# Placing the 128 blocks of each weight tile in DRAM with a step of four blocks from partition to partition

### What does this kernel compute?

```python
D_MODEL, SEQ, DEPTH, FFN_HIDDEN = 1024, 256, 1, 2816
def reference(x, c, ada_w, ada_b, ...):
    c_act = jax.nn.silu(c)
    mod = c_act @ ada_w[i] + ada_b[i]                      # ada_w: 1024 x 6144
    sh_m, sc_m, g_m, sh_f, sc_f, g_f = jnp.split(mod, 6, axis=-1)
    h = modulate(rms_norm(x, norm_mix_w[i]), sh_m, sc_m)
    y = nsa_mixer(h, nsa_w_in[j], nsa_cmp_pos[j], nsa_cmp_w1[j], nsa_cmp_w2[j], nsa_qk_norm[j], nsa_w_out[j])
    x = x + g_m[:, None, :] * y
    h = modulate(rms_norm(x, norm_ffn_w[i]), sh_f, sc_f)
    x = x + g_f[:, None, :] * swiglu(h, ffn_w_gate[i], ffn_w_up[i], ffn_w_down[i])
    return x
```

### What was edited?

`QUAD` becomes 32. It is used in two places, in the load and in the host's layout, so both follow: partition p = 4a + b at place 32b + a becomes p = 32a + b at place 4b + a. In the load, a counts 32 and b counts 4 before; after, a counts 4 and b counts 32.

```diff
 STREAM_AT = [sum(width for _, _, width in PLAN[:n]) for n in range(len(PLAN) + 1)]
-QUAD = 4
+QUAD = 32
 TILE_AT = {(name, n): at for at, (name, n, _) in enumerate(PLAN)}
```

### What does the profiler show before the change?

The page is one execution under the profiler, slowest core; times in us unless marked ns, Lnnn a source line. Parts: engine busy times, 40 slices in busy tenths (PEclk is TensorE's granted clock), DMA queues, the critical chain, the costliest instruction groups (busy, mean ns, idle before and its releaser), DMA issues.

```text
span 217.0 us, 2040 instructions; the slowest of 8 cores (214.7 to 217.0 us)
## 1 busy us (share of the span) xinstructions
PE 172.8 (80%) x725; PEld 76.2 (35%) x725; DVE 104.5 (48%) x231; ACT 39.0 (18%) x99; POOL 29.8 (14%) x53
## 2 busy tenths in 40 slices
PE   0379899999999469597667994799798877688894
PEld 0124344444434169253234441333222123133442
DVE  0373859095597959349998982204700001010103
ACT  2221000000060103163898102200001100020000
POOL 7074000029905030000000000000000000000000
PEclk9999999999999958758889699698888888888887
DMA  6999999999999999999999999999999999999981
GB/s 134 254 370 335 341 347 347 338 359 331 349 346 340 322 354 326 335 352 319 334 344 317 352 349 349 355 335 331 356 347 349 326 344 328 329 338 343 331 258 47
DMA packets 11387, 70.33 MB, mean 324 GB/s; under 512 B 1264, under 2 KB 1776, under 8 KB 3312
## 3 DMA queue, kind: packets, MB, share of 16 engines
q1 hardware_dynamic: 10944, 69.47, 94.3%
q10 hardware_dynamic: 432, 0.71, 1.3%
HBM read 70.05 MB, written 0.13 MB: 323 GB/s over the span
## 4 chain that ended last, share of the span: by engine, by line
PE 39%; DMA 35%; DVE 15%; ACT 4%; POOL 2%; issue 2%; SPq 1%; DVEq 0%
DMA ring<-stream 35%; PE bank L797 14%; PE bank L773 11%; DVE ring L561 6%; PE bank L914 4%; PE bank L871 3%; DVE blocks L615 3%; POOL root L362 2%; PE bank L937 2%; DVE hT L590 1%; ACT prob L459 1%; DVE prob L675 1%; ACT prob L452 1%; SPq L318 1%; ACT pt L465 1%
## 5 line engine op out<-in xcount | busy, mean ns | idle before, releaser
L561 DVE CUSTOM_DVE_ANT_0 ring<-ring,c_all,small 128x1024 f32<-128x1024 f32 x44 | 55.3, 1293 | 26.9 <-DMA ring<-stream 26.7
L773 PE MATMUL bank<-ring,h2T 128*64 128x512 f32 (+1 forms) x192 | 49.6, 662 | 8.2 <-DMA ring<-stream 7.5
L797 PE MATMUL bank<-ring,hT 128*128 128x512 f32 x96 | 42.4, 592 | 0.0
L773 PEld LDWEIGHTS bank<-ring,h2T 128*64 128x64 f32 x192 | 14.6, 155 | 39.8 <-issue 21.1
L797 PEld LDWEIGHTS bank<-ring,hT 128*128 128x128 f32 x96 | 17.7, 190 | 19.6 <-issue 19.6
L362 POOL TENSOR_TENSOR root<-var,minus_half 128x2 f32<-128x2 f32 (+4 forms) x5 | 6.4, 1277 | 76.6 <-DVE var L723 45.6
L914 PE MATMUL bank<-kT,qz 128*128 128x512 f32 x16 | 12.8, 920 | 0.9 <-DVE negmax L675 0.9
L773 PE MATMUL bank<-ring,actT 128*64 128x256 f32 x80 | 12.0, 446 | 1.4 <-issue 0.8
L740 DVE SCALAR_TENSOR_TENSOR sg<-th,bank 128x512 f32<-128x512 f32 (+1 forms) x3 | 1.9, 640 | 23.0 <-ACT th L511 23.0
L382 POOL TENSOR_SCALAR bias<-dist,small 128x256 f32<-128x256 f32 x8 | 8.6, 1077 | 28.3 <-PE bank L791 28.3
L745 DVE SCALAR_TENSOR_TENSOR act_f<-sg,bank 128x512 f32<-128x512 f32 (+1 forms) x3 | 1.9, 644 | 19.4 <-PE bank L773 19.4
(11 more groups left out here) (170 smaller groups left out, 165.1 us busy)
## 6 DMA issues: line engine op xcount, KB each, us to landing
ring<-stream SPq DMA_DIRECT2D x63, 1024.0 KB, 27.0
ring<-stream SPq DMA_DIRECT2D x10, 256.0 KB, 6.8
x_nat<-x_nat SPq DMA_DIRECT2D x1, 512.0 KB, 6.0
x_nat<-x_nat ACTq DMA_DIRECT2D x1, 512.0 KB, 9.3
ring<-stream SPq DMA_DIRECT2D x1, 192.0 KB, 28.1
small<-small ACTq DMA_DIRECT2D x1, 121.0 KB, 6.2
result<-out_sb ACTq DMA_DIRECT2D x1, 64.0 KB, 1.6
result<-out_sb SPq DMA_DIRECT2D x1, 64.0 KB, 1.7
```

The lines of the kernel that those rows point to most:

```text
L561: ins = v.tensor_tensor_reduce(part, part, c_all[:], 1.0, small[:, bias_at + a:bias_at + a + 1], ALU.mult, ALU.add, out[:, a:a + 1])
L773: ins = t.matmul(out[TQ * ct:TQ * ct + TQ, 0:n], lhs, rhs[:, ct * n:(ct + 1) * n], start=first, stop=last)
L797: last = t.matmul(bank[banks[tt]][:, :], hT[:, k, tt * P:(tt + 1) * P], w, start=(k == 0), stop=(k == KD - 1))
```

### How fast was the old version?

| | before |
|---|---|
| time, median of 2 runs | 220.64 us (219.89 to 221.4) |
| the profiled execution's own time | 218.85 us |
| its span (slowest core) | 217.0 us (cores: 214.7 to 217.0) |
| mean granted clock of the cores | 0.860 to 0.878 |
| TensorE matmul busy | 172.8 us (80%) |
| VectorE busy | 104.5 us (48%) |
| read from HBM by that core | 70.05 MB, 323 GB/s over the span |
| chain that ended last | PE 39%, DMA 35%, DVE 15% |
| issue to landing of a 1 MB tile, median | 27.0 us |

### Did it help?

New time over old: 3.0595, so slower.

| | before | after |
|---|---|---|
| time, median | 219.87 us (219.34 to 221.4, 10 runs) | 673.02 us (670.81 to 676.46, 11 runs) |
| ratio, 95% interval | | 3.0595 [3.0519, 3.0671] |
| the profiled execution's time, its span | 218.85, 217.0 us | 674.42, 672.6 us |
| span of the cores | 214.7 to 217.0 us | 666.7 to 672.6 us |
| mean granted clock of the cores | 0.860 to 0.878 | 0.607 to 0.625 |

The kernel became three times slower. In some executions the cores of one die run longer than those of the other at a lower granted clock; no ratio here uses such an execution, and the 415.24 us of the run with eight parts and the page of the first experiment (320.46 us) come from two of them.

The account below looks back on a forecast made before the run. The prediction took the weight stream to bound the kernel: 69.47 MB on four engines, 751 to 796 us, with time before and behind it 762 to 807 us; engines faster by a tenth gave 690 us, range 640 to 810.

Parts of the forecast that it names:

- What bounds the kernel: All tiles through the SP queue: the weight stream, 69.47 MB at 333 to 349 GB/s, was said to bound the kernel.
- Four parts: In each tile load, outermost dimension 4 instead of 32 was said to leave four DMA engines instead of sixteen.
- The sum: Stream on four engines, 751 to 796 us, plus time before and behind it: 762 to 807 us, lowered to 690 us.
- an estimate of a tenth: In the stream's rate: an engine should be faster by a tenth at a quarter of the draw, giving 690 us.
- the lower end: Whole kernel at the fastest slice's rate, 370 GB/s over sixteen engines, 92.5 GB/s for four: 762 us.
- the upper end: Whole kernel at the steady 349 GB/s over sixteen engines, 87 GB/s for four: 807 us.
- a slip of 2 us: At the kernel's end: about 5.5 us were counted behind the stream's last landing at 209.3.
- TensorE's work hides: In the matrix work beside the loads: it was said to hide in the stream, with no time of its own added.
- The way to no slowdown: In the loads: still sixteen engines, only address order changed, 330 to 349 GB/s, about 220 us; within 2% had chance 0.09.

Follow-up runs that it names:

- the first experiment: The changed kernel with each tile loaded by four transfers of 32 rows instead of one of 4 by 32, blocks left in their new places: 321.47 us.

### Why was the prediction right in its direction, its cause and its range, and where a step was off?

The main cause of the measured outcome is that each load of a tile runs on four DMA engines instead of sixteen: the packets took 25.0% of sixteen engines' time instead of 94.3%, and the stream moved at 106 GB/s instead of 333 to 349. The time went from 219.87 to 673.02 us at a ratio of 3.0595 [3.0519, 3.0671].

**What bounds the kernel: the stream of weights.** Right. 69.47 MB went through the queue at 333 to 349 GB/s with the DMA engines 99 to 100% busy, and after the change they go through it at some 106 GB/s with the sixteen engines 25% busy on average.

**Four parts, because the pattern's outermost dimension falls from 32 to 4.** Right, and shown. The packets that end a part fell from 16 to 4 per tile (10944 packets on the queue before, 10056 after). With other places for the blocks, each part's 32 blocks in a row, and the four parts kept, the kernel took 673.51 us, with the same 10056 packets. With a pattern of 8 by 16 blocks there were eight ends per tile, and the rate, after a slow start, settled at 212 GB/s, twice that of four. The rule that the prediction drew from the Trainium skill ("DMA: Bandwidth & Descriptors", "Why a DMA increments its semaphore by 16 and not by 1"), that the parts are the largest number up to 16 that divides the outermost sizes of both sides, agrees with the packet counts for 4, 8, 16, 32 and 128 here.

**The sum.** It scaled the rate of an engine among sixteen, 21.8 to 23.1 GB/s, to four engines, and took an estimate of a tenth off for the lighter load: 690 us. No row stood behind that tenth and no run shows it, and it was the term that was mis-sized. With four engines at work the rate of an engine was 26.5 GB/s (8192 B in 309 ns), 21% over 21.8 and 15% over 23.1. With it the stream alone is 69.47 MB / 106 GB/s = 655 us. The trace before held the 309 ns: the median 8 KB packet took 309 ns already, and only the mean, 382 ns, held the crowding. Here the median of a packet was the price to take for four engines, and the mean the one for sixteen. That 690 us lies within 3% of 673.02 is partly luck: it is a tenth off the lower end, which rests on one fastest slice, and a tenth off the upper end, from the steady rate, would have given 726 us. There is a slip of 2 us as well: behind the last landing at 209.3 us the span before, 217.0 us, has 7.7 us left and not 5.5.

**TensorE's work hides.** Right: it was busy for 252.5 us instead of 172.8, at a mean granted clock of 0.61 instead of 0.87, and its part of the chain of work that ended last fell from 39% to 3%.

**The way to no slowdown: sixteen engines, any order of addresses, some 220 us.** It did not come about, and as stated it was too simple. A pattern of 16 by 8 blocks does use sixteen engines (10944 packets, 98.8% busy) and takes 315.87 us at 228 GB/s: a block takes 586 ns in the median instead of 309. The new places with four transfers of 32 rows per tile use sixteen engines as well and take 321.47 us; there the form of the transfers is to blame and not the places, since plain places in the same form take 320.71 us and in one transfer per tile 219.02.

Why 32 rows at a time are slow no trace says by itself. "SBUF — State Buffer" of the Trainium skill, section "Door 1: The DMA port swizzle (why `[64,N]` ≈ `[32,N]`)", states that the rate depends on how many of the 16 ports the partitions reach; by its table the partitions 0 to 31 reach 8, and half of its 435 GB/s is some 218, as an estimate. The measured 221 GB/s over the slowest core's span is near it. But another core, in the run with plain places in four transfers, moved 239 to 271 GB/s in the second half of its time, so 218 was no ceiling, and the ports stay a likely reading that no run here tested. They can't be the whole of it as counted so: the pattern of 16 by 8, and that of 8 by 16 in its slow start (117 to 126 GB/s), write all 128 partitions in one transfer and have blocks as slow, 586 ns in the median of each. For the pattern of 16 by 8 the cause stays open. It changes both where a part's blocks lie in DRAM and which partitions a part writes, and no run separated the two. A limit on the total rate is not the cause: the same sixteen engines moved 333 to 349 GB/s before the change. What 32 KB steps would cost with one transfer in sixteen parts was not tried either: the changed pattern has only four.

### What carries over to other kernels?

Before a host layout is rearranged for the sake of addresses, write down the pattern that the load then carries, and look at its outermost dimension: here it set how many DMA engines worked, 4, 8 or 16. Count the queue's packets less the blocks, per transfer: that is the number of parts, and a DMA share of a quarter or a half that stays the same through the run says so too. Sixteen parts did not yet mean full rate; the time of one block against its best (586 against 309 ns) told whether the engines got in each other's way.

### What did the runs show of the hardware that was not expected?

- Sixteen busy engines moved 330 to 350 GB/s or 228 GB/s of the same 8 KB blocks. At the lower rate a block took 586 ns in the median, 1.9 times the 309 of an undisturbed one; at the higher one the median stays 309, and one block in twenty took 712 or more.
- With a pattern of 8 by 16 blocks, eight engines began at 117 to 126 GB/s and came to 212 by themselves, on the slowest core after a third of the run and on the fastest within some 50 us. The same load thus ran at two rates, with blocks of 586 and of 309 ns at the same share of busy engines.
- The places of the blocks inside a tile's megabyte cost nothing measurable in the two pairs that changed them alone: 673.02 and 673.51 us with four parts, 321.47 and 320.71 us with four transfers of 32 rows. Both pairs ran below the full rate, where a small cost could hide. At the full rate the order before and the plain one took 219.87 and 219.02 us, each in one transfer of sixteen parts per tile.
